# Scores ahead of the weighing, and their exponential ahead of the inverse, in each attention visit of a two-layer decoder step

### What is the reference?

```python
def window_attention(q, k, v, dist, key_ok, rel_table, sinks):
    s = jnp.einsum('nqkgd,nskd->nkgqs', qg, k) * (HEAD_DIM ** -0.5)
    s = jnp.where(mask, s + bias, NEG_INF)
    p = jax.nn.softmax(jnp.concatenate([s, sink], axis=-1), axis=-1)[..., :-1]
    return jnp.einsum('nkgqs,nskd->nqkgd', p, v)

def trunk_layer(x, ...):
    proj = (rms_norm(x, g_pre1) * (1 + sc1) + sh1) @ w_in     # b_g, c_g, xc, q, k, v, gates
    y_conv = (b_g * short_conv(c_g * xc)) @ w_br_conv
    y_attn = window_attention(q, k, v, ...) @ w_br_attn
    mixed = (sigmoid(g1) * y_conv + sigmoid(g2) * y_attn) @ w_o
    x = x + ga1 * rms_norm(mixed, g_post1)
    h2 = rms_norm(x, g_pre2) * (1 + sc2) + sh2
    return x + ga2 * rms_norm(relu(h2 @ w_ff1) ** 2 @ w_ff2, g_post2)
```

### What was edited?

The second event of each unit is put together in another order. With u the unit, n the next one, and the step after the bar placed behind the following dense product:

- before: wd u, sc n, fd u, ex n, pr n | fo u
- after: sc n, wd u, ex n, fd u, pr n | fo u

On TensorE the scores of the next unit's second block come ahead of the weighing; on ScalarE their exponential comes ahead of the inverse. VectorE's order (fd, pr, fo) stays as it was, and every instruction and wait is the same.

```diff
-        events.append([("wd",) + u] + (score(units[i + 1], 1)[:1] if more else []) + [("fd",) + u] + (score(units[i + 1], 1)[1:] if more else []) + [("fo",) + u])
+        events.append((score(units[i + 1], 1)[:1] if more else []) + [("wd",) + u] + (score(units[i + 1], 1)[1:2] if more else []) + [("fd",) + u]
+                      + (score(units[i + 1], 1)[2:] if more else []) + [("fo",) + u])
```

### What did one profiled run look like?

How to read it: one execution, slowest core, us unless ns; L and a number is a source line. 1 busy time by engine, 2 the same in 40 slices (tenths; PEclk the granted TensorE clock), 3 DMA queues, 4 the chain that set the end, 5 groups by cost and what they waited for, 6 DMA issues and landing times.

```text
span 2458.8 us, 44749 instructions; the slowest of 8 cores (2451.3 to 2458.8 us)
## 1 busy us (share of the span) xinstructions
PE 2394.6 (97%) x16704; PEld 1444.3 (59%) x16704; DVE 1019.1 (41%) x1975; ACT 1001.0 (41%) x1811; POOL 246.8 (10%) x470
## 2 busy tenths in 40 slices
PE   6899999999999999999999999999999999999997
PEld 4555666665667655556665556665555666555564
DVE  1256441335551435561145644043647215465512
ACT  2444442344452445353244454244535324444421
POOL 1110111111011010011010000100000101001000
PEclk9899999999999999999999999999999999999999
DMA  9765789987668855367556465775545755635561
GB/s 187 128 109 96 119 141 148 157 144 131 115 113 138 203 99 91 66 128 118 100 91 109 71 125 104 120 174 114 100 70 87 119 100 95 106 68 89 94 105 58
DMA packets 75647, 278.42 MB, mean 113 GB/s; under 512 B 8688, under 2 KB 9840, under 8 KB 75376
## 3 DMA queue, kind: packets, MB, share of 16 engines
q0 software_dynamic: 67104, 244.35, 60.2%
q1 hardware_dynamic: 8336, 31.21, 3.8%
HBM read 509.60 MB, written 14.17 MB: 213 GB/s over the span
## 4 chain that ended last, share of the span: by engine, by line
PE 87%; DVE 4%; DMA 4%; issue 2%; ACT 2%; POOL 0%; DVEq 0%; ACTq 0%; SPq 0%; POOLq 0%
PE pall L568 87%; DMA wslot<-w_in 2%; DVE att L1019 1%; DVE big L1019 1%; DVE hu L1019 1%; DMA wslot<-w_ff 1%; DMA xT<-xin 1%; DVE hu L1053 1%; ACT att L951 0%; ACT L893 0%; ACT L935 0%; POOL wslot L1312 0%; ACT att L956 0%; DVE xT L1019 0%; ACT rstd L893 0%
## 5 line engine op out<-in xcount | busy, mean ns | idle before, releaser
L568 PE MATMUL pall<-hu,wslot 128*128 128x384 bf16 (+2 forms) x7776 | 1284.5, 323 | 16.0 <-DVE hu L1053 7.9
L568 PEld LDWEIGHTS pall<-hu,wslot 128*128 128x128 bf16 x7776 | 753.2, 98 | 501.6 <-issue 51.2
L568 PE MATMUL pall<-big,wslot 128*128 128x384 bf16 (+3 forms) x5512 | 901.0, 318 | 5.7 <-DVE big L1019 4.7
L568 PEld LDWEIGHTS pall<-big,wslot 128*128 128x128 bf16 x5512 | 526.4, 98 | 333.7 <-issue 15.5
L1019 DVE TENSOR_TENSOR big<-big 128x384 bf16<-128x384 bf16 (+2 forms) x481 | 166.2, 353 | 328.7 <-ACT big L937 313.7
L937 ACT ACTIVATE big<-pall 128x384 bf16<-128x384 f32 (+1 forms) x384 | 178.2, 481 | 244.6 <-PE pall L568 242.4
L1019 DVE TENSOR_TENSOR att<-att,Etab 128x1024 bf16<-128x1024 f32 (+1 forms) x144 | 171.4, 1193 | 182.0 <-ACT att L951 181.5
L1019 DVE TENSOR_TENSOR big<-pall,big 128x384 bf16<-128x384 f32 (+1 forms) x288 | 151.4, 542 | 146.2 <-PE pall L568 120.2
L904 ACT ACTIVATE sqr<-pall 128x384 bf16<-128x384 f32 (+1 forms) x96 | 46.3, 482 | 379.3 <-PE pall L568 379.3
L1019 DVE TENSOR_TENSOR hu<-hu,rstd 128x768 f32<-128x768 f32 (+1 forms) x96 | 89.3, 930 | 237.2 <-ACT rstd L895 237.2
L1312 POOL DMA_DIRECT2D wslot<-w_ff x192 | 101.4, 529 | 838.8 <-PE pall L568 838.5
(11 more groups left out here) (90 smaller groups left out, 1075.5 us busy)
## 6 DMA issues: line engine op xcount, KB each, us to landing
wslot<-w_ff POOLq DMA_DIRECT2D x192, 512.0 KB, 10.5
wslot<-w_in POOLq DMA_DIRECT2D x150, 512.0 KB, 9.5
wslot<-w_ada POOLq DMA_DIRECT2D x48, 512.0 KB, 12.4
wslot<-w_brc POOLq DMA_DIRECT2D x24, 512.0 KB, 7.4
wslot<-w_bra POOLq DMA_DIRECT2D x24, 512.0 KB, 6.5
wslot<-w_o POOLq DMA_DIRECT2D x24, 512.0 KB, 6.9
xT<-xin SPq DMA_DIRECT2D x12, 768.0 KB, 12.3
yout<-xT SPq DMA_DIRECT2D x24, 384.0 KB, 10.0
```

Of the source, the lines that this page charges most:

```text
L568: return pe.e.matmul(out, lhsT=lhsT, rhs=rhs, start=start, stop=stop, **kw)
```

### How long did it take before?

| | |
|---|---|
| time, median of 3 runs | 2465.1 us (2462.94 to 2573.11) |
| profiled execution, its own time | 2460.34 us |
| its span on the slowest core | 2458.8 us (cores: 2451.3 to 2458.8) |
| TensorE clock granted, by core | 0.991 to 0.995 |
| PE busy | 2394.6 us, 97% of the span |
| DVE busy | 1019.1 us, 41% |
| ACT busy | 1001.0 us, 41% |
| chain that ended last | PE 87%, DVE 4%, DMA 4%, issue 2%, ACT 2% |

### Did it help?

New time over old: 0.9961, so close to no change.

| | before | after |
|---|---|---|
| time, median (8 runs each) | 2464.02 us | 2453.55 us |
| lowest | 2460.33 us | 2452.51 us |
| ratio after to before | | 0.9961, 95% interval 0.9948 to 0.9974 |
| span of core 5 in the profiled executions | 2452.4 us | 2442.8 us |
| PE busy on the slowest core | 97% | 98% |

The kernel became faster by 0.39%, about 10 us. The medians go over all executions, while the ratios leave out those in which the cores of one die were granted a lower clock; one of the six compared executions of the second experiment was touched by it all the same (2480.95 us, the other five 2452.69 to 2456.0), and its interval is wide for that reason.

A forecast was written before the change was run, and what follows sets the result against it. The prediction took TensorE, busy for 97% of the span, to bound the kernel where the change acts. From 2465 us it took off 4 us, about half of TensorE's waits for VectorE's products, giving 2461 us, range 2451 to 2471.

The forecast's parts named there:

- The visit: In one attention visit: weighing some 0.3 us later, table product about 2 us earlier, ScalarE free some 0.7 us earlier.
- all of the recorded waits together: TensorE's whole wait for VectorE's products, 8.7 us in 18 waits; if all of it went, the time would be 2456 us.
- The share of attention: About half of TensorE's 8.7 us of waits for VectorE's products belongs to attention and goes: a gain of 4 us.
- The way to the other side: TensorE holds at the scores for the first block's exponential: 0.2 us in each of 70 visits, 14 us, so 2479 us.

The follow-up runs named there:

- the second experiment: The kernel before with ScalarE's order alone changed, the exponential of the scores ahead of the inverse: 2455.02 us median, ratio 0.9985 (0.9944 to 1.0026).

### Why was the prediction right, and its gain too small?

**The cause.** Before the change VectorE's product with the table of bias and mask waited for an exponential that ScalarE began only after the inverse of the previous unit. Behind it, in VectorE's order, stood products that empty the banks TensorE writes next, and TensorE waited for those. Its waits for VectorE's products were 8.7 us in 18 before, 13 of them with 6.9 us in the attention stages; with the exponential ahead of the inverse these 13 are gone, 2.1 us in 5 waits behind the attention are left, and the time fell from 2464.02 to 2453.55 us (ratio 0.9961, 0.9948 to 0.9974). ScalarE's order carries this: changed alone, it left waits of 2.5 us and a median of 2455.02 us, where the kernel before ran at 2463.64 us beside it. TensorE's order changed alone made the kernel slower, 2470.94 us, with waits of 15.3 us. And when neither was changed but VectorE took the table product behind the next product that frees a bank, the waits fell to 3.8 us and the time to 2455.43 us. This shows that VectorE's place in line was the link between the late exponential and TensorE for most of the gain.

**The visit.** For one visit (the second event of a unit) the prediction had worked out that the weighing would start 0.3 us later, that the exponential would fill ScalarE's wait for the denominator, and that the table product would follow the denominator at once, 2 us earlier. In the trace after the change the weighing starts 0.32 us behind the scores; the table product starts 1.67 us after the visit's first product, where it was 3.89 us before, so 2.2 us earlier; its idle wait of 2.46 us is gone. The logarithm's wait fell from 0.86 to 0.27 us, and ScalarE was done with both 3.19 us after the visit's first product instead of 3.79, so 0.6 us earlier where 0.7 was forecast. This part was right.

**The size.** The prediction was right that little of VectorE's and ScalarE's idle time lies on the path that sets the end: VectorE's idle time before the table products fell by 129 us, ScalarE's before the logarithms by 90, and the kernel gained 10. It forecast 4 us, half of TensorE's 8.7 us of waits for VectorE, and 2461 us. The time of 2453.55 us lies within its range of 2451 to 2471, but the gain was about two and a half times as large, and larger than all of the recorded waits together, which the prediction took for 2456 us. So the margin of the range held the result, and not the sum. Two terms were mis-sized.

- The share of attention was guessed as half, and not looked up. On core 5, 13 of the 18 waits lie in the attention stages, with 6.9 of the 8.7 us, and all 13 are gone after the change, as they are on the other seven cores. So are three shorter ones, of 0.10 to 0.13 us, which the profile does not count among the 18. That makes 16 places with 7.28 us of recorded idle time.
- The recorded idle time was taken for the cost of a wait, and it is less. At those 16 places the products moved forward by 9.31 us in all, 0.13 us each more than the record showed. The reason can be read in one of them. In the kernel before, the convolution's three products start at 973.23 us and the next dense product at 974.14 us, 0.91 us later; after the change the same two start at 971.74 and 972.24 us, 0.50 us apart. So the wait cost 0.41 us, and its record is 0.24 us. From the timeline of the kernel before:

```profile
973.23 0.66 PE L568 MATMUL pall<-hu,diag 128*128 128x384 bf16 x3
973.44 0.55 DVE L1019 TENSOR_TENSOR big<-pall,big 128x384 bf16<-128x384 f32 x1
```

A product of 384 columns is recorded with some 0.326 us, but eight of them take 1.46 us, so they start 0.16 us apart, (1.46 - 0.326) / 7. The record of one reaches 0.16 us into the place of the next, and an idle time that is counted from its end leaves out up to about that much; a hold-up that is shorter shows as no wait at all. Four such places on core 5, with no idle time recorded, gave another 0.57 us. The Trainium skill ("Perfetto Trace Analysis", section "Identifying the Most-Contended Engine") says that the busy share of the matrix products is not a good measure of how close a kernel is to roofline, because pipelined products look smaller in the trace. No run here measures the distance to roofline, and the reason differs from this trace: a product looks larger in it, recorded with 0.326 us where the next one starts after 0.16 us, so that part of a hold-up counts as busy time.

**The way to the other side.** The prediction feared that TensorE would hold at the scores until the first block's exponential had emptied their two banks, at 0.2 us in each of 70 visits. After the whole change the trace has no such wait. Where TensorE's order was changed alone and ScalarE still made the inverse first, it has four waits for an exponential, 0.7 us together, but they are not these: each stands ahead of the scores of the next first block, which wait until the second block's late exponential has emptied the banks. The two parts depend on each other: the early scores only put off the denominator, unless ScalarE takes them at once.

**What stays open.** Whether TensorE's order adds anything to ScalarE's is a matter of about half a microsecond, at one product on core 5 (0.42 us of wait without it, none with it). The times, 2453.55 us with both and 2455.02 us with ScalarE's order alone, are too close to tell these two apart. Why VectorE's table product put later brought some 2 us less than the whole change (2455.43 against 2453.55 us) was read from the waits that it left, and not tested.

### What carries over to other kernels?

When an engine that works in order holds up the busiest one, look for what stands in front of the late instruction in its own line, and then for what that waits for: here a product on VectorE waited for ScalarE, and a bank stood behind it. Put the instruction that can run at once (the exponential of scores already made) ahead of the one that must wait for another engine, and check that moving the producer earlier does not put off what the other engine waits for. Size the gain from the busiest engine's waits, stage by stage, and from the distance between the starts of its products with and without a stall, since the recorded idle time leaves a part out.

### What did the runs show of the hardware that was not expected?

- Idle time recorded ahead of a matrix product understated the cost of a stall: 7.28 us recorded at 16 places on core 5, 9.31 us gained at them.
- The same change of order on one engine costs time or is free by what the engine beside it does: TensorE's scores ahead of the weighing cost about 7 us alone, and with ScalarE's order changed as well no stage lost by it.
- Cores that do the same work differ by three quarters of the gain: in the kernel before, the spans run from 2451.3 us at a mean granted clock of 0.995 (core 6) to 2458.8 us at 0.991 (core 7). From the one profiled execution to the other the spans of the cores fell by 2.7 us (core 6) to 12.7 us (core 1), while the 16 products gained 9.25 to 9.31 us on every core. A change of this size is read from the same core's products stage by stage, and not from two spans.
